# Input projection in a Strassen form: seven block products for eight, one half of the tokens after the other

**Trace summary.** How to read it: one execution, slowest core, us unless ns; L and a number is a source line. 1 busy time by engine, 2 the same in 40 slices (tenths; PEclk the granted TensorE clock), 3 DMA queues, 4 the chain that set the end, 5 groups by cost and what they waited for, 6 DMA issues and landing times. The chain is left out here.

```text
span 2514.9 us, 39609 instructions
## 1 busy us (share of the span) xinstructions
PE 2361.2 (94%) x13417; PEld 2006.1 (80%) x13418; DVE 1318.0 (52%) x1764; ACT 1001.9 (40%) x1649; POOL 478.4 (19%) x374
## 2 busy tenths in 40 slices
PE   3999999999999999989989994999999999999995
PEld 2788888887888877886768883888999999999992
DVE  6763233222111118876742546886866285656645
ACT  4300000000111105665423222886867385656655
POOL 1011111111222212100016442111212121121210
PEclk9999999999999998999999996999999999999998
DMA  7124332421446536437966434999999598887987
GB/s 268 51 67 150 138 112 90 144 67 67 155 163 232 194 143 228 167 101 254 299 197 208 155 113 155 340 355 354 294 316 292 145 328 275 245 265 239 287 281 284
DMA packets 312809, 516.61 MB, mean 205 GB/s; under 512 B 23437, under 2 KB 228773, under 8 KB 303400
## 3 DMA queue, kind: packets, MB, share of 16 engines
q1 hardware_dynamic: 282074, 418.81, 48.8%
q0 software_dynamic: 18000, 65.54, 10.2%
q10 hardware_dynamic: 12672, 31.46, 3.2%
HBM read 385.50 MB, written 130.24 MB: 205 GB/s over the span
## 5 line engine op out<-in xcount | busy, mean ns | idle before, releaser
L329 PE MATMUL proj_psum<-h_hi,proj_w_hi 128*128 128x512 f32 x1216 | 484.7, 399 | 10.7 <-DVE h_lo L431 9.6
L330 PE MATMUL proj_psum<-h_lo,proj_w_hi 128*128 128x512 f32 x1216 | 482.3, 397 | 0.0
L331 PE MATMUL proj_psum<-h_hi,proj_w_lo 128*128 128x512 f32 x1216 | 482.3, 397 | 0.0
L489 DVE COPY proj_out<-proj_psum 128x512 f32<-128x512 f32 x152 | 123.0, 813 | 599.3 <-PE proj_psum L331 598.3
L1855 PE MATMUL moe_p_gu<-moe_hi_gu,moe_xT_hi 128*128 128x256 f32 x1504 | 428.4, 285 | 0.8 <-DVE moe_xT_lo L2017 0.8
L1856 PE MATMUL moe_p_gu<-moe_lo_gu,moe_xT_hi 128*128 128x256 f32 x1504 | 424.2, 282 | 0.0
L1857 PE MATMUL moe_p_gu<-moe_hi_gu,moe_xT_lo 128*128 128x256 f32 x1504 | 424.1, 282 | 0.0
L1765 DVE TENSOR_TENSOR moe_lo_gu<-raw_gu,moe_hi_gu 128x1024 fp32r<-128x1024 f32 x256 | 302.9, 1223 | 45.6 <-ACT moe_hi_gu L1759 45.6
L1855 PEld LDWEIGHTS moe_p_gu<-moe_hi_gu,moe_xT_hi 128*128 128x128 f32 x1504 | 286.2, 190 | 3.1 <-issue 1.2
L1856 PEld LDWEIGHTS moe_p_gu<-moe_lo_gu,moe_xT_hi 128*128 128x128 f32 x1504 | 286.4, 190 | 2.1
L1857 PEld LDWEIGHTS moe_p_gu<-moe_hi_gu,moe_xT_lo 128*128 128x128 f32 x1504 | 286.2, 190 | 0.0
(11 more groups left out here) (316 smaller groups left out, 3609.4 us busy)
## 6 DMA issues: line engine op xcount, KB each, us to landing
raw_gu<-in_w_exp_gate SPq DMA_DIRECT2D x256, 256.0 KB, 6.3
raw_gu<-in_w_exp_up SPq DMA_DIRECT2D x256, 256.0 KB, 7.2
raw_d<-in_w_exp_down SPq DMA_DIRECT2D x128, 512.0 KB, 9.8
projected<-proj_out SPq DMA_DIRECT2D x38, 1024.0 KB, 4.2
proj_raw<-in_w_in SPq DMA_DIRECT2D x38, 512.0 KB, 10.9
proj_w_rest<-in_w_ada SPq DMA_DIRECT2D x8, 2048.0 KB, 9.7
y_sum<-proj_w_rest SPq DMA_DIRECT2D x20, 512.0 KB, 9.5
out_cut<-proj_cut ACTq DMA_DIRECT2D x32, 256.0 KB, 3.0
```

The source lines that it names most:

```text
L329: pe.matmul(bank, w_hi[:, u, k, :], h_hi[:, k, tok], start=(k == 0), stop=False)
L330: pe.matmul(bank, w_hi[:, u, k, :], h_lo[:, k, tok], start=False, stop=False)
L331: return pe.matmul(bank, w_lo[:, u, k, :], h_hi[:, k, tok], start=False, stop=(k == KD - 1))
L489: ins = dve.tensor_copy(view[:, ds(tg * per, per), :], psum[:, u, tg, :].rearrange("p (m r) -> p m r", r=dilation))
```

**Old kernel.**

| what | value |
|---|---|
| median of three runs | 2518.83 us (2514.62 to 2529.57) |
| span of the profiled execution | 2514.9 us |
| TensorE busy | 2361.2 us (94%) |
| VectorE busy | 1318.0 us (52%) |
| ScalarE busy | 1001.9 us (40%) |
| GpSimd busy | 478.4 us (19%) |
| last copy of a projection bank begins | 938.4 us |

**Reference program.**

```python
        mod = jax.nn.silu(c) @ w_ada[layer] + b_ada[layer]
        sh_m, sc_m, gt_m, sh_f, sc_f, gt_f = jnp.split(mod, 6, axis=-1)
        h = _rmsnorm(x, g_pre_mix[layer]) * (1.0 + sc_m[:, None]) + sh_m[:, None]
...
    proj = h @ w_in
    splits = [POOL_WIDTH, POOL_WIDTH + ATT_WIDTH, POOL_WIDTH + 2 * ATT_WIDTH,
              POOL_WIDTH + 3 * ATT_WIDTH, POOL_WIDTH + 3 * ATT_WIDTH + D_MODEL]
    u, q, k, v, gate_pool, gate_att = jnp.split(proj, splits, axis=-1)
```

**Patch.** The projection is written as products of two by two blocks: a group is one pair of column tiles (two blocks of 128 columns), two halves of the features (4 x 128 each) and one half of the tokens (two blocks of 512). For each group seven products are made from sums and differences of blocks, in place of eight from the blocks themselves, and the sums are formed into the four quarters of the group when the banks are read. There are 38 groups: 19 pairs with the first 1024 tokens, then the same 19 pairs with the second 1024. The right-hand blocks (of `h`) and their sums are cut into high and low parts once for each half; those of the second half are made during the first, go through a buffer in DRAM, and replace the first ones at the change of halves. The left-hand sums (of the weights) are formed by VectorE in each group, and their seven blocks of 128 x 512 are cut by ScalarE and GpSimd in four slots.

```diff
+    HALF, BLK = SEQ // 2, 512
+    PAIRS = IN_TILES // 2
+    GROUPS = 2 * PAIRS
...
+    R11, T2, R21, T3, T4, T1, R22, R12 = range(8)
+    NP = 7
+    SLOT = (0, 1, 2, 3, 0, 1, 2)
+    BANK = (0, 1, 0, 1, 2, 3, 4)
+    FIRST_ORDER = (0, 2, 1, 3, 4, 5, 6)
...
+        raw = s.sb("raw", [P, 2, KD, 2 * P])
+        l_sum = s.sb("l_sum", [P, 4, HK, P])
+        l_hi, l_lo = s.sb("l_hi", [P, 4, HK, P], F32R), s.sb("l_lo", [P, 4, HK, P], F32R)
...
+        v_late = [s.sb(f"v{i}", [P, 2, HK, BLK], F32R) for i in range(4)]
+        v_soon = [s.sb(f"v{i}", [P, 2, HK, BLK], F32R) for i in range(4, NP)]
+        v_of = dict(zip((T2, T4, T3, T1, R11, R21, R22), v_late + v_soon))
+        v_hi = lambda i: v_of[i][:, 0, :, :]
+        v_lo = lambda i: v_of[i][:, 1, :, :]
+        psum = s.ps("psum", [P, 8, 512])
...
+        def left(g, u, kh):
+            return raw[:, g % 2, ds(HK * kh, HK), ds(u * P, P)]
+
+        def left_block(g, i):
+            S1, S2, S3, S4 = (l_sum[:, n, :, :] for n in range(4))
+            return (left(g, 0, 0), S2, left(g, 0, 1), S3, left(g, 1, 1), S1, S4)[i]
+
+        def tile(g, u):
+            return out[:, g % 2, ds(u * HALF, HALF)]
+
+        def quarter(g, u, c):
+            r = dilation_at(g)
+            return tile(g, u).rearrange("p (r m) -> p m r", r=r)[:, ds(c * (BLK // r), BLK // r), :]
+
+        def bank_of(g, i):
+            return psum[:, BANK[i], :].rearrange("p (m r) -> p m r", r=dilation_at(g))
...
+                def stage_high(i):
+                    act.wait_ge(multiplied, product(PAIRS - 1, i))
+                    act.wait_ge(stage_loaded[i], 16)
+                    right_high(i, stage(i))
+
+                def left_high(g, i):
+                    if g >= GROUPS:
+                        return
+                    if i in (0, 2, 4):
+                        act.wait_ge(raw_loaded[g % 2], 16 * (g // 2 + 1))
+                    else:
+                        act.wait_ge(s_ready, 4 * g + (4 if i == 6 else 3))
+                    if i >= 4:
+                        act.wait_ge(multiplied, product(g, i - 4))
+                    elif g:
+                        act.wait_ge(multiplied, product(g - 1, 3 if i == 3 else i + 4))
+                    copy(l_hi[:, SLOT[i], :, :], left_block(g, i)).then_inc(l_hi_ready, 1)
+
+                def take_t(g):
+                    act.wait_ge(multiplied, product(g, 0))
+                    if g >= 2:
+                        act.wait_ge(stored[g % 2], 32 * (g // 2))
+                    copy(t_of(g), bank_of(g, 0)).then_inc(t_taken, 1)
+
+                def take_c11(g):
+                    act.wait_ge(multiplied, product(g, 2))
+                    copy(quarter(g, 0, 0), bank_of(g, 2)).then_inc(c11_taken, 1)
...
+                right_high(R21, early_block[R21])
+                for t in range(4, KD):
+                    mean_square(t)
+                take_t(0)
+                for step in (9, 11, 13, 15):
+                    evict(step)
+                left_high(0, 4)
+                act.wait_ge(by_dve, 8)
+                act.wait_ge(by_act, 8)
+                right_high(R22, early_block[R22])
+                act.wait_ge(blocks_ready, 3)
+                right_high(T2, early_block[T2])
+                take_c11(0)
+                right_high(T3, early_block[T3])
+                right_high(T1, early_block[T1])
+                act.wait_ge(blocks_ready, 4)
+                right_high(T4, early_block[T4])
                 for g in range(GROUPS):
-                    if g + 2 < GROUPS:
-                        for t in range(2 * g + 4, 2 * g + 6):
-                            mean_square(t)
-                    act.wait_ge(h_ready, QUARTERS * (g + 1))
-                    nc.scalar.activation(group(h_hi, g), h_of(g), ACT.Copy).then_inc(h_hi_ready, 1)
-                    if g + 2 < GROUPS:
-                        t = 2 * g + 5
-                        act.wait_ge(recips, t + 1)
-                        nc.scalar.activation(x_tile(t), x_tile(t), ACT.Copy, scale=rstd[:, t:t + 1]).then_inc(odd_scaled, 1)
-                for j in range(1, PAIRS):
-                    for u in range(2):
-                        weight_high(j, u)
-                    for n in later_of(j):
-                        act.wait_ge(cut_loaded[n % CUT_RAW], 16 * (n // CUT_RAW + 1))
-                        if n:
-                            act.wait_ge(cut_stored, 32 * n)
-                        nc.scalar.activation(cut[:, 0, :].bitcast(F32R), later_raw(n), ACT.Copy).then_inc(cut_hi_ready, 1)
-                        act.wait_ge(cut_lo_ready, n + 1)
-                        for part in range(2):
-                            act.dma_start(later_cut(n, part), cut[:, part, :]).then_inc(cut_stored, 16)
+                    last = g == PAIRS - 1
+                    if g:
+                        take_t(g)
+                        left_high(g, 4)
+                        if last:
+                            stage_high(0)
+                    left_high(g, 5)
+                    if last:
+                        stage_high(1)
+                    if g:
+                        take_c11(g)
+                    left_high(g, 6)
...
+                def left_low(g, i):
+                    if g < GROUPS:
+                        pool.wait_ge(l_hi_ready, NP * g + i + 1)
+                        pool.tensor_tensor(l_lo[:, SLOT[i], :, :], left_block(g, i), l_hi[:, SLOT[i], :, :], ALU.subtract
+                                           ).then_inc(l_ready, 1)
+
+                def right_low(i):
+                    pool.wait_ge(v_hi_ready[i], 1)
+                    pool.tensor_tensor(v_lo(i), early_block[i], v_hi(i), ALU.subtract).then_inc(r_ready[i], 1)
...
-                def three(u, tg, k):
-                    tok = ds(tg * 512, 512)
-                    bank = psum[:, u, tg, :]
-                    pe.matmul(bank, w_hi[:, u, k, :], h_hi[:, k, tok], start=(k == 0), stop=False)
-                    pe.matmul(bank, w_hi[:, u, k, :], h_lo[:, k, tok], start=False, stop=False)
-                    return pe.matmul(bank, w_lo[:, u, k, :], h_hi[:, k, tok], start=False, stop=(k == KD - 1))
-
-                def pair_of_tiles(j):
-                    for u in range(2):
-                        pe.wait_ge(lo_ready[u], j + 1)
-                        for tg in range(TG):
-                            pe.wait_ge(taken[u], TG * j + tg + 1)
-                            for k in range(KD):
-                                mm = three(u, tg, k)
-                            mm.then_inc(summed[u], 1)
+                def multiply(g, i, first_of_half):
+                    pe.wait_ge(l_ready, NP * g + i + 1)
+                    if first_of_half:
+                        pe.wait_ge(r_ready[i], 1 if isinstance(g, int) and g == 0 else 2)
+                    if i == 2:
+                        pe.wait_ge(t_taken, g + 1)
+                    elif i == 3:
+                        pe.wait_ge(u2_taken, g + 1)
+                    elif not (isinstance(g, int) and g == 0):
+                        pe.wait_ge({0: c11_taken, 1: u3_taken, 4: c21_taken, 5: z_taken, 6: w_taken}[i], g)
+                    bank, slot, again = psum[:, BANK[i], :], SLOT[i], i in (2, 3)
+                    for k in range(HK):
+                        pe.matmul(bank, l_hi[:, slot, k, :], v_hi(i)[:, k, :], start=(k == 0 and not again), stop=False,
+                                  skip_group_check=again)
+                        pe.matmul(bank, l_hi[:, slot, k, :], v_lo(i)[:, k, :], start=False, stop=False, skip_group_check=again)
+                        mm = pe.matmul(bank, l_lo[:, slot, k, :], v_hi(i)[:, k, :], start=False, stop=(k == HK - 1),
+                                       skip_group_check=again)
+                    mm.then_inc(multiplied, 1)
+
+                def group(g, first_of_half=False):
+                    for i in range(NP):
+                        multiply(g, i, first_of_half)
...
+                multiply(0, 0, True)
+                for step in range(8, 12):
                     turn(step)
-                first_pair(0, 0, 12, 16)
-                first_pair(1, 0, 16, 20)
-                first_pair(0, 1, 20, 24)
-                first_pair(1, 1, 24, 28)
-                pe.wait_ge(h_ready, FOUR_UNTIL)
-                first_pair(0, 2, 28, 32)
-                first_pair(0, 3, 32, 32)
-                pe.wait_ge(h_ready, QUARTERS * GROUPS)
-                first_pair(1, 2, 32, 32)
-                first_pair(1, 3, 32, 32)
-
-                with pe.Fori(1, ROW_PAIR) as j:
-                    pair_of_tiles(j)
-                pe.wait_ge(ones_ready, 1)
+                multiply(0, 2, True)
+                for step in range(12, 16):
+                    turn(step)
+                for i in FIRST_ORDER[2:]:
+                    multiply(0, i, True)
+                for g in range(TURNED_FIRST, TURNED_FIRST + 4):
+                    for i in range(NP):
```

(193 more changed lines are left out.)

561 lines of the change are left out of this document (333 added, 228 removed).

**After the run.** Slower: a run takes 0.61% more time than it did.

The changed kernel takes 2531.2 us (median of 10 runs, 2529.54 to 2538.53) where the kernel before takes 2515.66 us in the same comparison: a ratio of 1.0061, 95% interval 1.0049 to 1.0074. It is 0.6% slower. The profiled execution has a span of 2536.8 us against 2514.9.

What follows compares the result with a forecast made beforehand. TensorE was taken to bound the projection, with the other engines keeping up in steady groups. Fewer matmuls less start, change of halves and scattered waits, 106 - 10 - 8 - 8 = 80 us less, gave 2439 us, range 2416 to 2468 us.

Steps and rivals of the forecast that it cites:

- Fewer matmuls, 106 us: TensorE's projection: 3648 matmuls become 3192 at the same spacing of 0.2326 us, 106 us less, all on the path.
- The start, 10 us: First group: needs all seven right-hand blocks, made on VectorE and ScalarE, so TensorE waits between products; 10 us extra.
- The change of halves, 8 us: Seven low parts beside VectorE's usual work make about 23 us against 19.5 us of matmuls; with waits, 8 us lost.
- Scattered waits, 8 us: Products 2 and 3 need a bank read within one product of 2.8 us, engines serving in order; 8 us lost.
- The forecast of a slower end: Each group's chain across three engines stalls TensorE 3 us more, 37 times: 111 us, 2550 us; slower by over 0.5%: 0.05.

**Why the prediction was wrong.**

The prediction was 2439 us, 80 us faster; measured were 2531.2 us, 0.6% slower. The main cause: the seven products do save 121 us of TensorE's stream, but VectorE, ScalarE and SyncE, each serving strictly in order, keep TensorE waiting in a few groups, which costs 105 us, where the prediction had 8 us for waits. With three changes that leave every product, sum and cut in place (the store of a group with window means issued behind the loads, ScalarE not waiting for GpSimd in between, three low parts moved off GpSimd) the kernel took 2466.9 us, 0.9817 of the time before (0.9781 to 0.9852); with the first two of them alone it took 2475.9 us.

Below, the 38 groups of seven products are counted from 0; an undisturbed one takes 19.22 us, and what a group "loses" is its length beyond that. The last product ends 18 us later than before, and the terms add up to that: 121 us saved, 19 us given back at the start, 10 us at the change of halves, 105 us in the groups named below and 5 us more at the row sums of the modulation.

- **Fewer matmuls, 106 us.** The mechanism held and the size was low: 3648 matmuls became 3192, and an undisturbed tile of 22.40 us became an undisturbed group of 19.22 us, 38 times, 121 us less. The smaller number gives 106 us of it, as predicted; the other 14 us come from a distance of 0.2288 us between matmuls instead of 0.2333, which the prediction didn't have.
- **The start, 10 us.** This term was mis-sized: it came to 19 us. The first group lost 38 us and the four with the transposes of the second half 7 us; the first two tiles of the kernel before had lost 19 us, and the stream now began 7 us earlier. The prediction priced each operation at its duration alone, while GpSimd works beside VectorE there: a difference on VectorE took 6.47 us while GpSimd made a low part for 6.53 us, and 2.29 us without. With GpSimd's three low parts moved to VectorE the first group fell from 57.6 to 46.0 us; the time of the whole kernel isn't told apart from that without this move (0.9825 of the time before). By the Trainium skill, "SBUF — State Buffer", section "SBUF: two separate sides", VectorE and GpSimd share a pair of ports as an exclusive lock for a whole instruction; the trace agrees, as VectorE's 6.47 us end 2.1 us after GpSimd's operation does. By "Perfetto Trace Analysis", section "Optimizing Scalar/DVE Operations", of the Trainium skill, offloading between these two might not help; here taking work back from GpSimd made the first group 11.6 us shorter.
- **The change of halves, 8 us.** Right: group 19 took 29.5 us, 10 us beyond the undisturbed length.
- **Scattered waits, 8 us, since the three engines keep up in the steady groups.** This is the step that failed. The loads were put at 7, 6 and 9 us a group for VectorE, ScalarE and GpSimd; in groups 10 to 15 they were 11.3, 5.4 and 11.6 us, and there the engines did keep up, as TensorE doesn't wait. But the steady groups aren't all, and an average says nothing of order. Groups 7 to 9 lost 47 us, groups 26 to 28 38 us, and the groups with cuts of the weights of later stages, 20 to 25 and 29 to 34, 20 us. Three mechanisms lie behind them:
  - SyncE issues in order. The store of a group with window means waits for VectorE to finish them, and the loads that VectorE and ScalarE need next stand behind it (VectorE idle for 10.76 us, ScalarE for 17.8 and 20.3 us at a time). With these stores issued behind the loads, and nothing else changed, groups 7 to 9 took 87.3 us instead of 105.1 and groups 26 to 28 80.0 instead of 95.5, and the kernel 2499.0 us.
  - ScalarE waits for GpSimd in the middle of its stream. With that wait moved, groups 20 to 25 took 115.4 us instead of 125.0, and the kernel 2509.7 us.
  - VectorE's work comes in lumps at a bad place. A window mean takes it for 3 to 10 us, and some stand in front of a read for which TensorE stops: the fourth product is added onto the bank of the second, so VectorE must have read that bank within one product of 2.75 us after the second ends. In the longest such wait, 17.0 us, VectorE was idle for 10.76 us for its load and then made a window mean for 7.5 us. A lump alone does no harm: in groups 10 to 15 an operation of 4.9 us on the average stands once in each group, behind that read, and TensorE doesn't wait. With both changes above groups 7 to 9 still lost 30 us; with the window means left out as well they took 59.1 us and groups 26 to 28 58.8, against 57.7 undisturbed, and the kernel 2427.9 us. Some of that 30 us is ScalarE waiting for the store that was moved back (13.6 us, of which TensorE waited 10.3), which goes too when the means are left out; how much each is alone isn't shown.
- **The forecast of a slower end** named this chain of three engines, but spread evenly as 3 us in each of 37 groups, with a chance of one in twenty. The gaps of over 0.6 us in the stream came to a like sum (137 us, against 15 before), but in a few groups.
- **The clock** was no term at all. After a long wait TensorE starts its matmuls 0.426 us apart instead of 0.23, the lower of its two levels (1.2 and 2.4 GHz): the 12 matmuls from 87.7 us on, after a wait of 17.4 us, all ran so. The granted clock was 0.79 over groups 7 to 9. In the whole stream 110 distances between matmuls are of this kind (0.35 to 0.5 us), which is 22 us beyond the full pace, against 3 us before; they are part of the losses above.

What stays open: why the row sums in group 16 cost 13 us against 8 before, and how much of group 0 (46.0 us at best) could be hidden. Neither was tried.

**What to carry to other kernels.**

Before a form that takes more, smaller steps is adopted, don't ask only whether each helper engine's average load fits, but how long its longest lump of side work is and what stands behind it in order. Here one read had to come within one product of 2.75 us; window means of 3 to 10 us and waits of 11 to 20 us for late loads stood in its way, while a lump of 4.9 us behind it cost nothing. Look in each in-order issuer, DMA queues above all, for a request that waits for late work ahead of requests that early work needs. And price an operation of VectorE beside a GpSimd operation at the duration it has there, not alone.

**What the runs showed of the hardware.**

- VectorE and GpSimd didn't share, they took turns: a scaling of 128 x 1024 float32 took 4.83 us beside a GpSimd subtraction of 4.97 us, and 0.75 us after it; a difference of 128 x 2048 took 6.47 us beside one of 6.53 us, and 2.29 us with GpSimd idle. VectorE's busy time counts this waiting, so its 43.57 us in the first group fell to 37.50 us when it was given three operations of GpSimd's.
- Matmuls of 512 columns were 0.2333 us apart before (22.40 us for 96) and 0.2288 us after (19.22 us for 84), both at a granted clock of 1.00. The 2% are worth 14 us over the stream; what makes the difference wasn't looked into.
